# Five engine programs emitted without a frame of blocks and its closing barrier

**Profiler page.** How to read it: one execution, slowest core, us unless ns; L and a number is a source line. 1 busy time by engine, 2 the same in 40 slices (tenths; PEclk the granted TensorE clock), 3 DMA queues, 4 the chain that set the end, 5 groups by cost and what they waited for, 6 DMA issues and landing times.

```text
span 303.7 us, 2681 instructions; the slowest of 8 cores (301.5 to 303.7 us)
## 1 busy us (share of the span) xinstructions
PE 219.4 (72%) x870; PEld 149.2 (49%) x870; DVE 225.4 (74%) x316; ACT 149.0 (49%) x194; POOL 18.5 (6%) x29
## 2 busy tenths in 40 slices
PE   4140096697978928589986539459999989869783
PEld 1130043255353626478765428347877656536452
DVE  0668626647286678787877699799999988788875
ACT  3000335060330625447985523927998877877620
POOL 2010101000012010020003000300000000010000
PEclk9999999599895985758999958759999999999999
DMA  7999999999999999999999999999999999999941
GB/s 182 286 346 340 334 343 337 345 333 331 344 343 341 330 356 332 339 325 353 336 338 336 327 323 344 333 340 340 334 343 338 340 332 333 338 319 330 282 193 35
DMA packets 14848, 97.00 MB, mean 319 GB/s; under 512 B 1649, under 2 KB 1905, under 8 KB 4210
## 3 DMA queue, kind: packets, MB, share of 16 engines
q1 hardware_dynamic: 14832, 96.82, 95.2%
q10 hardware_dynamic: 2, 0.01, 0.0%
HBM read 96.56 MB, written 0.26 MB: 319 GB/s over the span
## 4 chain that ended last, share of the span: by engine, by line
DMA 39%; PE 23%; DVE 20%; issue 13%; SPq 2%; ACT 2%; POOL 1%; POOLq 0%; DVEq 0%; ACTq 0%
DMA raw<-in_w_in 29%; DVE w_lo L501 13%; PE bank L763 12%; DMA raw<-in_w 10%; PE bank L727 6%; PE bank L788 4%; DVE raw L464 2%; SPq L295 2%; ACT w_hi L377 1%; POOL rstd L332 1%; DVE part L576 1%; PE bank L821 1%; DVE hidden L591 0%; ACT L404 0%; DVE h_hl L507 0%
## 5 line engine op out<-in xcount | busy, mean ns | idle before, releaser
L501 DVE TENSOR_TENSOR w_lo<-raw,w_hi 128x1024 fp32r<-128x1024 f32 x117 | 140.4, 1230 | 43.5 <-ACT w_hi L377 42.8
L377 ACT ACTIVATE w_hi<-raw 128x1024 fp32r<-128x1024 f32 x117 | 120.2, 1053 | 81.2 <-DMA raw<-in_w_in 58.4
L763 PE MATMUL bank<-w_hi,h_hl 128*128 128x512 f32 x168 | 77.9, 463 | 26.2 <-DVE w_lo L501 22.9
L763 PE MATMUL bank<-w_lo,h_hl 128*128 128x512 f32 x168 | 72.0, 428 | 0.0
L464 DVE SCALAR_TENSOR_TENSOR raw<-raw,c_act 128x1024 f32<-128x1024 f32 x48 | 57.3, 1236 | 12.2 <-DMA raw<-in_w_mod 12.0
L763 PEld LDWEIGHTS bank<-w_hi,h_hl 128*128 128x128 f32 x168 | 35.1, 209 | 46.4 <-issue 21.7
L727 PE MATMUL bank<-raw,h 128*128 128x512 f32 x64 | 36.9, 741 | 24.7 <-DMA raw<-in_w_in 24.7
L763 PEld LDWEIGHTS bank<-w_lo,h_hl 128*128 128x128 f32 x168 | 35.4, 211 | 6.1 <-issue 0.2
L727 PEld LDWEIGHTS bank<-raw,h 128*128 128x128 f32 x64 | 15.1, 243 | 44.6 <-issue 39.3
L788 PEld LDWEIGHTS bank<-stack,halves 128*128 128x128 f32 x232 | 31.7, 201 | 4.7 <-ACT halves L393 2.4
L788 PE MATMUL bank<-stack,halves 128*128 128x64 f32 x232 | 31.0, 280 | 0.8 <-ACT halves L393 0.7
(11 more groups left out here) (109 smaller groups left out, 124.0 us busy)
## 6 DMA issues: line engine op xcount, KB each, us to landing
raw<-in_w SPq DMA_DIRECT2D x27, 1024.0 KB, 25.0
raw<-in_w_in SPq DMA_DIRECT2D x24, 1024.0 KB, 30.5
raw<-in_w_mod SPq DMA_DIRECT2D x22, 1024.0 KB, 28.4
raw<-in_w_p SPq DMA_DIRECT2D x6, 1024.0 KB, 30.9
raw<-in_w SPq DMA_DIRECT2D x12, 512.0 KB, 21.2
raw<-in_w_o SPq DMA_DIRECT2D x4, 1024.0 KB, 27.7
raw<-in_w_mod SPq DMA_DIRECT2D x4, 512.0 KB, 15.6
early<-in_early SPq DMA_DIRECT2D x1, 721.0 KB, 12.3
```

Of the source, the lines that this page charges most:

```text
L377: nc.scalar.activation(w_hi[:, (p - 1) % SPLIT_RING, 0:rows * NB], weight("split", b, k, rows), ACT.Copy)\
L501: nc.vector.tensor_tensor(w_lo[:, at_i, 0:rows * NB], weight("split", b, k, rows), w_hi[:, at_i, 0:rows * NB].bitcast(fp32), ALU.subtract) ...
L763: ins = nc.tensor.matmul(total[b % 2][:, :], stationary(b, k0 + k), w[:, at_i, k * NB:(k + 1) * NB], start=i == 0 and k == 0 and w is w_hi ...
```

**Timings so far.**

| what | value |
| --- | --- |
| time, median of 3 runs | 306.81 us (306.66 to 307.54) |
| time of the profiled execution | 305.47 us |
| its span, slowest core (core 6) | 303.7 us |
| spans of the 8 cores | 301.5 to 303.7 us |
| busy: PE / PE weight loads / DVE / ACT / POOL | 72% / 49% / 74% / 49% / 6% of the span |
| bytes moved by the core's DMA engines | 97.00 MB, mean 319 GB/s |

**Reference program.**

```python
c_act = jax.nn.silu(c)
mod = (c_act @ w_mod[l] + b_mod[l]).reshape(bsz, N_MOD, d)
shift1, scale1, gate1 = mod[:, 0], mod[:, 1], mod[:, 2]
shift2, scale2, gate2 = mod[:, 3], mod[:, 4], mod[:, 5]
h = modulate(rmsnorm(x, g_mix[l]), shift1, scale1)
z = h @ w_in[l]
u_a, v_a, x_b, bg_c, cg_c, h_c, gate_logits = split_cols(z)
y_a = gmlp_branch(...) @ w_pa[l]
y_b = pool_branch(...) @ w_pb[l]
y_c = conv_branch(...) @ w_pc[l]
g = jax.nn.sigmoid(gate_logits).reshape(bsz, seq, N_BRANCH, d)
merged = g[:, :, 0] * y_a + g[:, :, 1] * y_b + g[:, :, 2] * y_c
x = x + gate1[:, None, :] * (merged @ w_o[l])
h = modulate(rmsnorm(x, g_ffn[l]), shift2, scale2)
ab = h @ w_13[l]
a, b = ab[..., :D_FF], ab[..., D_FF:]
x = x + gate2[:, None, :] * ((jax.nn.silu(a) * b) @ w_2[l])
return rmsnorm(x, g_final)
```

**Change tried.** The frame is gone. The five programs become plain functions, and they are called one after the other, each with its engine, so that their instructions stand directly behind the opening barrier. Nothing in the programs themselves differs. The jump into a block, the jump out of it, the drain and the closing barrier are no longer emitted.

```diff
--- before.py
+++ after.py
@@ -266,10 +266,7 @@
         def tiles(a):
             return a.rearrange("p (k t) -> p k t", t=OWN)
 
-        block = ctx.enter_context(nc.Block())
-
-        @block.sync
-        def _(sp):
+        def sp_program(sp):
             for n, (kind, b, k, rows) in enumerate(slabs):
                 if n == 2:
                     sp.dma_start(early[:, :], d["early"]).then_inc(s_early, 16)
@@ -299,8 +296,7 @@
                 sp.dma_start(d["out"][:, at_q, :], res[:, at_q, :]).then_inc(s_store, 16)
             sp.wait_ge(s_store, 32)
 
-        @block.gpsimd
-        def _(pool):
+        def pool_program(pool):
             nc.gpsimd.memset(ones[:, :], 1.0).then_inc(s_fill, 1)
             nc.gpsimd.memset(half[:, :], -0.5).then_inc(s_fill, 1)
             nc.gpsimd.memset(ident[:, :], 0.0).then_inc(s_ident, 1)
@@ -353,8 +349,7 @@
             nc.gpsimd.tensor_copy(whole[:, :, 0:OWN], hidden[:, (B_DOWN - 1 - B_UP) % 2, :, :]).then_inc(s_wrow, 1)
             root(2, OWN)
 
-        @block.scalar
-        def _(act):
+        def act_program(act):
             act.dma_start(row[:, :], d["row"]).then_inc(s_row, 16)
             for q in range(2):
                 act.wait_ge(s_cb, q + 1)
@@ -441,8 +436,7 @@
                     for step, *args in todo.get((b, i), ()):
                         step(*args)
 
-        @block.vector
-        def _(dve):
+        def dve_program(dve):
             steps = 0
             column_parts = 0
 
@@ -694,8 +688,7 @@
                 at_q = slice(q * KW, (q + 1) * KW)
                 nc.vector.tensor_tensor(res[:, at_q, :], res[:, at_q, :], rooted(2, OWN, KW), ALU.mult).then_inc(s_out, 1)
 
-        @block.tensor
-        def _(pe):
+        def pe_program(pe):
             def token_products(i, n, src, k0=0, k1=KD):
 
                 for k in range(k0, k1):
@@ -867,6 +860,12 @@
             token_products(2, OWN, x2, KW, KD)
             root_to_rows(2, OWN)
 
+        sp_program(nc.sync)
+        pool_program(nc.gpsimd)
+        act_program(nc.scalar)
+        dve_program(nc.vector)
+        pe_program(nc.tensor)
+
 
 def kernel(x, c, w_mod, b_mod, g_mix, w_in, gm_ln_g, gm_ln_b, gm_w_s, gm_b_s, w_pa, pool_w, pool_scale, w_pb,
            conv_w, w_pc, w_o, g_ffn, w_13, w_2, g_final):
```

**Predicted.** The prediction took the kernel to be bound by the weight stream between its two ends. From 306.81 us it took 0.05 and 0.3 us (306.46 us), then another 0.1 us, and predicted 306.35 us, range 305.6 to 307.0 us.

**Outcome.** The edit hardly moved the run time (-0.43%).

The changed kernel took 306.18 us (median of 12 runs, 305.37 to 307.38) beside 307.46 us for the kernel before (12 runs, 306.6 to 308.79): ratio 0.9957, 95% interval 0.9938 to 0.9976. That is 0.43% or 1.3 us faster, with 0.7 to 1.9 us in the interval. In every run of the changed kernel the time is 1.19 to 1.28 us longer than the longest span among the eight cores; in the profiled execution of before it was 305.47 less 303.7, or 1.77 us.

What follows compares the result with a forecast made beforehand.

Steps and rivals of the forecast that it cites:

- The stream of weights is untouched: Between the kernel's two ends: slabs keep the queue at work for 95.2% of the span, and the change touches nothing there.
- 0.05 us for each engine's jump into its block at the start: At the start: without the jump, the first slab would be asked for 0.05 us earlier, and the stream with it.
- 0.3 us for SyncE's part of the frame at the end: At the end: 0.3 us from SyncE leaving its program (303.4 us) to its closing barrier (303.7 us) goes.
- the long drains of other engines are off the path: At the end: other engines' drains cost nothing; ScalarE's is done at 294.6 us, and their wait for SyncE was idle.
- 0.1 us because the other engines finish leaving while SyncE still waits: Behind the last instructions: some of what each engine does there may run on four engines while SyncE waits, 0.1 us.
- the case in which half of it overlaps: Outside the span: about half of the 1.8 us overlaps, which gives the range's lower end, 305.6 us.
- a change within 0.3% as the likeliest case: Whole kernel: time within 0.3% of the kernel before, chance 0.66; the forecast of 0.15% faster lies inside it.
- a larger gain: Whole kernel: faster by over 0.3%, chance 0.27.
- The strongest way to a slower kernel: In the stream: late instruction fetches or shifted transfers free some buffers later, 1 us lost, 307.5 us; slower by over 0.3%: 0.07.

Runs made afterwards that it cites:

- a second chip: The changed kernel itself run once more beside the kernel before, on another chip: 301.36 us beside 302.17 us, ratio 0.9965 (0.9944 to 0.9987).

**Why the prediction was right in direction and short in size.**

**The main cause.** The gain comes from the end of the program, in two parts. First, SyncE's jump out of the block, its drain and the five-engine barrier stood behind the landing of the result: 0.37 us of the span (from the issue of the second store to the end 2.24 us before, 1.87 us after, medians of the eight cores). Second, and larger, the closing barrier held all engines until the last moment, so that what each does after its last instruction (its way out) began only then. Without it the others leave while SyncE still waits for the stores. No record lies behind the span, so the way out itself is inferred; what the runs show is its effect on the time of an execution less the longest span: 1.73 to 1.74 us before, 1.24 us after, so 0.50 us. The runs moved only the ends of the engines: with nothing but the barrier put back it was 1.74 us; with plain waits for the stores on the other four engines in place of a barrier 1.735 us; with such a wait on GpSimd alone 1.765 us, on TensorE alone 1.495 us; with a wait on GpSimd that ended 1.9 us earlier 1.235 us. Hence GpSimd's way out is the longest of the three measured, about 0.5 us longer than SyncE's, and now it is hidden behind the landing of the result, since GpSimd is done 3.3 us ahead of SyncE. ScalarE's and VectorE's were not measured singly; they may be as long, and they are hidden too, as their last records end at least 1.95 us ahead of SyncE's. Together 0.37 + 0.50 = 0.87 us, inside the intervals of both comparisons (0.7 to 1.9 us at first, 0.4 to 1.7 us on a second chip).

The Trainium skill, "Runtime: NRT & Kernel Launch", section "The ~15µs preamble/postamble breakdown", has a stage behind the kernel that waits for all engines to be done. The runs agree in so far as one engine that ends late is enough to lengthen the time (1.765 us outside the span with GpSimd late, 1.24 us without). The page's length for that stage, about 1.5 us, is nothing that the traces here can show, as no record lies outside the span; the part that the change could hide is 0.5 us.

**The stream of weights is untouched: held, as far as it can be seen.** The queue is at work for 95.2% of the span before and 95.7% after, with the same 14,832 packets.

**0.05 us for each engine's jump into its block at the start: missed, nothing shows.** The first slab is issued at 0.81 us on all eight cores, with and without the blocks. The Trainium skill, "Runtime: NRT & Kernel Launch", section "Instruction fetch mechanics", says that a taken branch out of the prefetched window stalls the fetch. This is no test of it: the trace of before has no record of a taken branch at the start, and no stall.

**0.3 us for SyncE's part of the frame at the end (jump, drain, barrier): right, slightly small.** The prediction counted from the record of SyncE's branch, at 303.4 us, to the closing event at 303.7 us, which are times rounded to a tenth. By the medians over eight cores, from the issue of the second store to the end, it is 0.37 us. With only the barrier in place and no jump it is 0.26 us, so the jump out costs about 0.11 us. That the long drains of other engines are off the path held too: ScalarE's (0.609 us) begins at 294.0 us and GpSimd's (0.774 us) at 299.3 us, and both are over more than 3 us ahead of the end.

**0.1 us because the other engines finish leaving while SyncE still waits: the term that was mis-sized.** The mechanism was named, but given a tenth of a microsecond without a row behind it. It is 0.50 us, the larger half of the gain. The profile of before gave the whole that lies outside the span, 1.77 us (1.73 to 1.74 us as the median over many runs), and could not say how it is made up. The prediction put the case in which half of it overlaps at the low end of its range; in fact 0.50 us did, more than a quarter.

**The sum and the chances.** The terms add up to 306.36 us; 306.35 us was forecast. Forecast were thus a gain of 0.46 us and a change within 0.3% as the likeliest case (0.66), with 0.27 for a larger gain; measured were 1.3 us or 0.43% (0.24 to 0.62%), and 0.35% (0.13 to 0.56%) on a second chip. That the predicted 306.35 us lies so near the measured 306.18 us is in part luck: the median of before, 306.81 us over its first 3 runs, was 307.46 us over 12, and 0.46 us less than that is 307.0 us. The parts that were traced make 0.87 us or 0.28%. The last 0.1 to 0.4 us of the measured gain is not explained; it is within the uncertainty of the runs, and whether it is real stays open.

**The strongest way to a slower kernel did not come.** It was a loss of 1 us in the stream, because the programs lie elsewhere in memory and the engines start a little apart. On the second chip the mean longest span was 0.52 us shorter (300.03 against 300.55 us), not longer.

**What to carry to other kernels.**

In this kernel the barrier of all engines behind the last store was paid twice: once in the span (0.26 us), and once more in that every engine's leaving starts only after it (0.50 us). Let each engine run out of its program as soon as its own work is done, and leave the wait for the stores to one engine whose way out is short: here SyncE's, not GpSimd's. To see such an effect, subtract the longest span from the time of each run; here that difference repeats within about 0.1 us, where the time itself scatters over more than 1 us.

**What was not expected of the hardware.**

The engines differ in how long the end of an execution comes after their last instruction. With SyncE alone last, the time was 1.24 us longer than the longest span; with TensorE last beside it 1.50 us; with GpSimd last beside it 1.77 us. And GpSimd's lead of 1.9 us was already enough to hide all of its share: 1.235 us outside the span, against 1.24 us with its lead of about 3.3 us.
